# First weights and x in nine smaller transfers, two feature tiles in turn, and a shorter warm-up, in a hybrid decoder block on eight cores

## The chip, the cores and the metric

One Trainium2 chip, all 8 cores. Each core has its own engines (TensorE, VectorE, ScalarE, GpSimd, SyncE) and 16 DMA engines, and in this kernel computes its own 64 of the 512 tokens without exchanging anything with the others. The time is device microseconds of the slowest core, the median over runs.

## The reference

One macaron block over 512 tokens with 16 meta tokens ahead of them, D = 1024, all in float32:

```
h = h + 0.5 * swiglu(rmsnorm(h, norm_ffn1), ffn1_w_gate, ffn1_w_up, ffn1_w_down)     # D_FF = 2816
u = rmsnorm(h, norm_mix)
gq, gk, gv, gr, glr, dq, dk, dv, iq, ik, iw, ga, gb = split_in(u @ w_in)
y_a = gla_mixer(gq, gk, gv, gr, glr, ...)        # gated linear attention, 4 heads
y_b = dsa_mixer(dq, dk, dv, iq, ik, iw, ...)     # sparse attention over the top 128 keys, 8 heads
merged = sigmoid(ga) * (y_a @ w_up_a) + sigmoid(gb) * (y_b @ w_up_b)
h = h + merged @ w_out
h = h + 0.5 * swiglu(rmsnorm(h, norm_ffn2), ...)
return rmsnorm(h, norm_final)[:, 16:]
```

Only the very start matters here: the first products x @ w_gate and x @ w_up of the first swiglu. The factor of rmsnorm that belongs to a token is applied to the products afterwards, so these need only x times the gain norm_ffn1.

## The kernel before, in words

Every core holds a window of 528 tokens as columns: hT is x, transposed, 8 tiles (k = 0 to 7) of 128 features by 528 tokens. The first swiglu runs over all 528 columns. Its weights come as a stream of tiles (STREAM, numbered g): g = 0 is the gate of feature tile 0, g = 1 the up of feature tile 0, g = 2 and 3 those of the next, and so on. The change and the prediction call g = 0, 1, 2, 3 feature tiles 0 to 3, and w0, w1 the weights of the first two. A weight tile is 128 x 1024 floats, 512 KB, the eight k side by side.

Products are exact to about float32: each operand is split into a high part (rounded to the type that TensorE multiplies fast) and a low part (the rest), and three products are summed, high x high, high x low, low x high, each for two halves of 264 tokens. So one feature tile and one k is a set of six matmuls (`chunk_mm`, L744 to L762), and a feature tile is eight sets.

The stage around the change, by engine, each working in its written order:

- SP (L386 to L417) issues the transfers: w0; x in four pieces of two k each (hT, semaphores h_in); w1 after the second piece; w2; five constants on one semaphore (consts2); then the stream, each tile when the slot of the tile three before it is free (`stream`, L362; it waits for w_lo).
- ScalarE (L494 to L508) casts: `hi` (L472) makes the high part wh of a weight tile and counts w_hi; `gained` (L479) makes the high part xh of one k and counts x_hi. It casts w0, x0 to x3, w1, x4, x5, then x6, x7 with the squares of x in between (`first_square`), then w2 and further squares.
- VectorE (L1253 to L1268) makes the low parts: `lo` (L1255) of a weight tile, counting w_lo, `x_low` (L1229) of one k, counting x_lo; then the sum of the squares (`first_add`). From feature tile 3 on, GpSimd makes the weights' low parts (L421).
- TensorE (L810 to L828) first multiplies a constant tile with itself as a warm-up, 36 products which the trace has as 72 instructions of L812; then k = 0 to 3 of feature tile 0, k = 0 to 3 of feature tile 1, and the same for k = 4 to 7. It waits for w_lo of the feature tile and x_lo of each k. Then feature tile 2, with the sum over squares (`few_sums`, L764) after its third set and the spreading of the norm's factor (`spread_few`, L770) after its sixth.

```
            elif g == 0:
                for ks in (range(0, 4), range(4, 8)):
                    chunk_mm(0, KT, xh, xl, (s["x_lo"], 0), ks)
                    chunk_mm(1, KT, xh, xl, None, ks)
```

Far behind, the last stage (the second swiglu's down product, L1211) waits for weights that SP loads into buffers as they come free.

Of the kernel before, what the change touches and what calls it, by code (L numbers as in the profile page):

```python
# [26 lines left out]
ALU = mybir.AluOpType  # L27
# [29 lines left out]
GLR = slice(GLR_ROWS[0], IW_ROW)  # L57
LINE = 592
BANK = 512
WARMUP = 36  # L60
CONSTS = 5
GATE_BANKS = (4, 5, 7)
SPAN, SPANS = 88, NT // 88
# [10 lines left out]
STACK = 32  # L74
U_LOW, P_LOW = slice(STACK, 2 * STACK), slice(2 * STACK, 3 * STACK)
CHUNKS = [(0, META)] + [(META + P * c, P) for c in range(SEQ // P)]

V_FFN1, V_MIX, V_FFN2, V_BLR = 0, 8, 16, 24
V_WLOW, V_XLOW = V_BLR + GH, V_BLR + GH + 1
# [12 lines left out]
G_END = len(STREAM)  # L92
K_OF = [i for n in PARTS for i in range(n)]
RAW, SPLIT = 3, 3

PAIR = [(0, 2, 6)[(_g - G_MISC - 1) % 3] if _g < G_MISC + 3 else (0, 2)[_g - G_MISC - 3] for _g in range(G_END)]

# [37 lines left out]
def build(nc, io):  # L135
    ctx = ExitStack()
    with ctx:
# [184 lines left out]
        def ring_at(name):  # L322
# [2 lines left out]
            return late[s_][:, :] if s_ in late else ring[:, s_, :]  # L325

        names = """vecs_in consts2 biases w_hi w_lo w_used evac x_hi x_lo squared ss_acc ss_sum rms_ok
            few_ok spread rstd_ok eps_ok lvl_cast ones_ok anew zh_ok wz_ok mz_ok ukeep_ok um_ok prm_ok ul_ok prm_in pl_ok gnorm_in
            sig gated gated2 act_hi act_lo line_mm line_ok line_st strip_in uown_g uown_ok u_ok hown_ok iw_mm iw_ok
            z_mm zb_ok iq_ev iqt_mm iqT_ok s_mm s_relu s_acc sum_mm tk tkm mask_ok gq_ev gqt_mm qo_ok softp_ok g_ok  # L330
            b_ok bl_ok ek_ok ke_ok bo_ok lvl_d lvl_e lvl_x qe_e qe_ok lv_mm lv_ok az_ok dq_ev dqt_mm dqT_ok wk_mm
# [2 lines left out]
            m_ok mt_mm mT_ok o_ev ot_mm h2_ok h2_sq x2_ok rms2_mm rms2_ok rstd2_ok f_sig f_t f_act ft_mm ft_ok  # L334
            ring_used fd_mm htok_mm h2tok_ok gfinal_in h3_ok h3_sq fin_mm fin_rms fin_rstd out_ok out_st ko_ok""".split()
        s = {n: sem(n) for n in names}
        h_in = [sem(f"h_in{n}") for n in range(KT // 2)]
        raw_in = [sem(f"raw_in{n}") for n in range(RAW)]
        ring_in = {n: sem(f"ring_in_{n}") for n in [*range(RING), *LATE]}

# [19 lines left out]
        @block.sync  # L360
        def _(sp):
            def stream(g):  # L362
                kind = STREAM[g]
                if kind[0] == "down":
                    _, m, k0, n = kind
                    src, cols = io["w_down1"][m][:, k0 * P:(k0 + n) * P], n * P
                elif kind[0] in ("gate", "up"):
                    src, cols = io["w_up1"][2 * kind[1] + (kind[0] == "up")], KT * P
                else:
                    src, cols = io["w_all"][0 if kind[0] == "misc" else 1 + kind[1]], KT * P  # L370
                if g >= RAW:
                    sp.wait_ge(s["w_lo"], g - RAW + 1)
                sp.dma_start(raw[:, g % RAW, 0:cols], src).then_inc(raw_in[g % RAW], 16)

            def own(name, cut=slice(None)):
                n, cols = LOAD[name], load_cols(name)
                if BEFORE[n] in late_free:
                    sp.wait_ge(*late_free[BEFORE[n]])
                elif BEFORE[n] is not None:
                    sp.wait_ge(*ring_free(LOADS[BEFORE[n]]))  # L380
                if name == LOADS[RING - 1]:
                    sp.wait_ge(s["lvl_cast"], 1)
                sp.dma_start(ring_at(name)[:, 0:cols][:, cut], io["w_own"][n][:, 0:cols][:, cut])\
                  .then_inc(ring_in[SLOT[n]], 16)

            stream(0)  # L386
            for n in range(KT // 2):
                sp.dma_start(hT[:, 2 * n:2 * n + 2, :], io["xT"][:, 2 * n:2 * n + 2, :]).then_inc(h_in[n], 16)
                if n == 1:
                    stream(1)  # L390
            for g in range(2, RAW):
                stream(g)
            for t, name in ((ident, "ident"), (admit, "admit"), (stack, "stack"), (masks, "lvlmask"), (wlr, "w_lr")):
                dst = t[GLR, :] if name == "w_lr" else t[:, :, :] if name == "lvlmask" else t[:, :]
                sp.dma_start(dst, io[name]).then_inc(s["consts2"], 16)
# [24 lines left out]
        def _(pool):  # L420
            def lo(g):  # L421
                cols = STREAM[g][3] * P if STREAM[g][0] == "down" else KT * P
                pool.wait_ge(s["w_hi"], g + 1)
                pool.tensor_tensor(wl[:, g % SPLIT, 0:cols], raw[:, g % RAW, 0:cols], f(wh[:, g % SPLIT, 0:cols]),  # L424
                                   ALU.subtract).then_inc(s["w_lo"], 1)

            pool.memset(mean[:, :], 1.0 / D).then_inc(s["ones_ok"], 1)
            pool.wait_ge(s["w_lo"], SPLIT)
            pool.wait_ge(s["ss_acc"], KT - 1)
            for g in range(SPLIT, G_END):  # L430
                if g == G_MISC + 2:
# [2 lines left out]
                if g == G_MISC + 2:  # L434
# [2 lines left out]

            pool.wait_ge(s["w_used"], G_END)
            pool.tensor_copy(um[:, :, :].rearrange("p k (i t) -> p k i t", i=3),
                             u[:, :, 0:STACK].unsqueeze(2).to_broadcast([P, KT, 3, STACK])).then_inc(s["um_ok"], 1)  # L440
            pool.memset(chunk0[:, :], 1.0).then_inc(s["anew"], 1)
            pool.wait_ge(s["anew"], 1)
            pool.memset(chunk0[:, OWN0:OWN0 + 1], 0.0).then_inc(s["anew"], 1)
            pool.wait_ge(s["tk"], 1)
            pool.memset(prm[:, :, :], 0.0).then_inc(s["prm_ok"], 1)
            pool.tensor_copy(ukeep[:, :, :], u[:, KT // 2:, OWN0:NT]).then_inc(s["ukeep_ok"], 1)

            pool.wait_ge(s["bo_ok"], 1)
            for l, m in enumerate(LEVELS):
# [19 lines left out]
        def _(act):  # L469
# [21 lines left out]

                act.activation(out, mean_square, ACT.Sqrt, bias=eps[:, :]).then_inc(then, 1)

            hi(0)  # L494
            act.wait_ge(s["vecs_in"], 16)
            for m in range(KT):
                if m % 2 == 0:
                    act.wait_ge(h_in[m // 2], 16)
                gained(m, V_FFN1)
                if m == 3:  # L500
                    hi(1)
                elif m in (5, 7):
                    first_square(m // 2 - 2)
            first_square(2)
            hi(2)
            for m in range(3, KT):
# [236 lines left out]
        def _(pe):  # L743
            def chunk_mm(g, kts, x_high, x_low, come=None, ks=None):  # L744

                ks = range(kts) if ks is None else ks
                if 0 in ks:
                    before = [n for n in range(g) if PAIR[n] == PAIR[g]]
                    if before:
                        pe.wait_ge(s["evac"], before[-1] + 1)  # L750
                    pe.wait_ge(s["w_lo"], g + 1)
                b = PAIR[g]
                for k in ks:
                    if come is not None:
                        pe.wait_ge(come[0], come[1] + k + 1)
                    w_h, w_l = (w[:, g % SPLIT, k * P:(k + 1) * P] for w in (wh, wl))
# [56 lines left out]
            for g in range(G_MISC):  # L813
# [9 lines left out]
                    elif m > 1:  # L823
                        chunk_mm(g, n, ah, al)
                elif g == 0:
                    for ks in (range(0, 4), range(4, 8)):
                        chunk_mm(0, KT, xh, xl, (s["x_lo"], 0), ks)
                        chunk_mm(1, KT, xh, xl, None, ks)  # L828
                elif g == 2:
                    chunk_mm(2, KT, xh, xl, None, range(0, 3))  # L830
                    few_sums()
# [123 lines left out]


            pe.wait_ge(s["u_ok"], KT)
            pe.wait_ge(s["um_ok"], 1)
            for i, (c, j) in enumerate((c, j) for c in UTOK_ORDER for j in range(2)):
                t0, n = CHUNKS[c]  # L960
                if i < 3:
# [48 lines left out]
            for t in range(TILES):  # L1010
# [13 lines left out]
                if t < 2:  # L1024
# [1 line left out]
                        pe.wait_ge(s["ut_ok"], 2 * len(CHUNKS))  # L1026
                        pe.wait_ge(s["ul_ok"], 2)
                    own_product(GATE_BANKS[1 + t], (("ga0", "ga1"), ("gb0",))[t], uo, BANK)
            pe.wait_ge(s["ukeep_ok"], 1)
            own_part(GATE_BANKS[2], "gb1", lambda k: ukeep[:, k - KT // 2, :], BANK, 1)  # L1030

            def weighted(m, bank, rows, out):
# [192 lines left out]
        def _(dve):  # L1225
# [27 lines left out]
            dve.memset(eps[:, :], EPS).then_inc(s["eps_ok"], 1)  # L1253

            def lo(g):  # L1255
                dve.wait_ge(s["w_hi"], g + 1)
                dve.tensor_tensor(wl[:, g, :], raw[:, g, :], f(wh[:, g, :]), ALU.subtract).then_inc(s["w_lo"], 1)

            lo(0)
            dve.wait_ge(s["vecs_in"], 16)  # L1260
            for m in range(KT):
                x_low(m, V_FFN1, 0)
                if m == 3:
                    lo(1)
            for m in range(1, KT):
                if m == 4:
                    lo(2)
# [109 lines left out]
            dve.scalar_tensor_tensor(out=zb[:, :, :], in0=zb[:, :, :], scalar=0.0, in1=softp[:, :, :], op0=ALU.min,  # L1377
                                     op1=ALU.subtract).then_inc(s["g_ok"], 1)
            dve.wait_ge(s["g_ok"], 1)
            dve.wait_ge(s["anew"], 2)  # L1380
            for h in range(GH):
                dve.tensor_tensor_scan(zb[:, h, :], chunk0[:, :], zb[:, h, :], 0.0, ALU.mult, ALU.add)\
                   .then_inc(s["b_ok"], 1)
# [45 lines left out]
            for l, m in enumerate(LEVELS):  # L1429
# [5 lines left out]
                if l:  # L1435
# [5 lines left out]
            dve.wait_ge(s["prm_ok"], 1)  # L1441
            dve.wait_ge(s["ap_ok"], 2)
            first_chunk(TILES)
            first_chunk(TILES + 1)
# [190 lines left out]
```

## Time and profile before

| | us |
|---|---|
| median of 3 runs (lowest, highest) | 692.13 (690.41, 693.24) |
| profiled execution | 692.86 |
| its span on the slowest core, core 3 | 691.1 |
| spans of the eight cores | 685.7 to 691.1 |
| TensorE busy in the span | 679.7 (98%) |

All times in the rows are microseconds from the span's start on core 3, unless another core is named. A timeline row has the start, the time it took, the engine, the line of the kernel, the operation, output and inputs, how many like instructions are merged into it (x2, x72), and in brackets the idle time of the engine before it with what ended it. PE is TensorE's multiplying, PEld its loading of weights, DVE is VectorE, ACT ScalarE, POOL GpSimd, SP SyncE; a q behind an engine's name is its sequencer, which also issues DMAs. Ends of matmuls are modelled, so rates are best read from starts.

### The profile page before, as it was taken

Reading aid. Unit: us, or ns where it says so; the run is one execution under the profiler, and the core shown is the slowest. Engines: PE = TensorE matmul, PEld = TensorE weight load, DVE = VectorE, ACT = ScalarE, POOL = GpSimd, SP = SyncE. Lnnn points to the kernel's source line nnn. Section 1 sums busy time; section 2 is a strip of 40 time slices with the busy share of each in tenths; the row PEclk is TensorE's granted clock in tenths of the full one; section 3 lists DMA queues with packets and bytes.
Section 4 is the critical chain, followed back from the end, with each engine's and each line's share of the span. In section 5 each row is a group of like instructions: output and inputs, shape, how many; then the busy total and the mean of one; then the engine's idle time right before and its main releaser. Section 6 shows DMA issues by size and latency. Waiting matters only on the chain.

```text
span 691.1 us, 11515 instructions; the slowest of 8 cores (685.7 to 691.1 us)
## 1 busy us (share of the span) xinstructions
PE 679.7 (98%) x5091; PEld 583.0 (84%) x5091; DVE 272.8 (39%) x348; ACT 210.3 (30%) x328; POOL 189.0 (27%) x132
## 2 busy tenths in 40 slices
PE   9999999999999999999999999999999999999986
PEld 9999999999999999999999998745676877863344
DVE  3553543354235423543364686195454000020101
ACT  4632322322222222222222562217644321111110
POOL 0144523632454245424542452010080000000000
PEclk9999999999999999999999999999999999999998
DMA  8356736733652134213422342559985889599994
GB/s 236 101 138 156 232 91 165 246 93 108 177 175 62 46 109 129 77 54 101 129 77 52 86 136 77 217 168 314 329 292 184 297 286 328 212 313 320 329 341 158
DMA packets 24505, 123.44 MB, mean 179 GB/s; under 512 B 2864, under 2 KB 5680, under 8 KB 19976
## 3 DMA queue, kind: packets, MB, share of 16 engines
q1 hardware_dynamic: 24008, 122.29, 55.8%
q8 instruction: 40, 0.66, 0.4%
q10 hardware_dynamic: 448, 0.43, 0.3%
q14 instruction: 9, 0.07, 0.0%
HBM read 122.42 MB, written 0.28 MB: 178 GB/s over the span
## 4 chain that ended last, share of the span: by engine, by line
PE 89%; DMA 8%; POOL 1%; ACT 1%; DVE 0%; issue 0%; SPq 0%; DVEq 0%; ACTq 0%
PE pb L759 57%; PE pb L796 8%; PE pb L1038 6%; DMA late_bias<-in_w_own 5%; PE pb L1019 4%; DMA raw<-in_w_up 3%; PE pb L1127 2%; PE pb L1211 2%; PE pb L940 1%; PE pb L1090 1%; PE pb L1069 1%; PE pb L1168 1%; POOL wl L424 1%; PE pb L788 1%; PE pb L967 1%; ACT wh L477 1%
## 5 line engine op out<-in xcount | busy, mean ns | idle before, releaser
L424 POOL TENSOR_TENSOR wl<-raw,wh 128x1024 fp32r<-128x1024 f32 (+2 forms) x94 | 170.8, 1821 | 260.8 <-ACT wh L477 231.0
L759 PE MATMUL pb<-xh,wh 128*128 128x264 f32 x784 | 161.0, 286 | 1.8 <-POOL wl L424 1.6
L759 PE MATMUL pb<-xl,wh 128*128 128x264 f32 x784 | 159.9, 285 | 0.0
L759 PE MATMUL pb<-xh,wl 128*128 128x264 f32 x784 | 159.8, 285 | 0.0
L477 ACT ACTIVATE wh<-raw 128x1024 fp32r<-128x1024 f32 (+2 forms) x97 | 80.6, 831 | 258.7 <-PE pb L759 235.5
L759 PEld LDWEIGHTS pb<-xh,wh 128*128 128x128 f32 x784 | 122.0, 188 | 4.0 <-DVE hT L1300 1.6
L759 PEld LDWEIGHTS pb<-xl,wh 128*128 128x128 f32 x784 | 121.6, 188 | 0.0
L759 PEld LDWEIGHTS pb<-xh,wl 128*128 128x128 f32 x784 | 121.5, 189 | 0.0
L759 PE MATMUL pb<-ah,wh 128*128 128x264 f32 x352 | 71.8, 285 | 0.0
L759 PE MATMUL pb<-ah,wl 128*128 128x264 f32 x352 | 71.6, 285 | 0.0
L759 PE MATMUL pb<-al,wh 128*128 128x264 f32 x352 | 71.6, 285 | 0.0
L1300 DVE SCALAR_TENSOR_TENSOR hT<-pb,hT 128x528 f32<-128x528 f32 x48 | 33.6, 707 | 71.7 <-PE pb L759 71.7
L759 PEld LDWEIGHTS pb<-ah,wh 128*128 128x128 f32 x352 | 54.8, 189 | 0.1
L759 PEld LDWEIGHTS pb<-al,wh 128*128 128x128 f32 x352 | 54.6, 188 | 0.0
L759 PEld LDWEIGHTS pb<-ah,wl 128*128 128x128 f32 x352 | 54.5, 188 | 0.0
L1279 DVE TENSOR_TENSOR g<-zg,sg 128x528 f32<-128x528 f32 x22 | 41.3, 1878 | 18.8 <-ACT sg L534 18.8
L1038 PE MATMUL pb<-pT,utok 128*128 128x256 f32 x192 | 44.7, 379 | 0.0
L1288 DVE TENSOR_TENSOR al<-actf,ah 128x528 fp32r<-128x528 f32 x22 | 35.7, 1621 | 19.0 <-ACT ah L538 19.0
L1251 DVE TENSOR_TENSOR zg<-pb,rstd 128x528 f32<-128x528 f32 x22 | 15.6, 708 | 64.1 <-PE pb L759 60.4
L1038 PEld LDWEIGHTS pb<-pT,utok 128*128 128x128 f32 x192 | 34.8, 190 | 4.2
L796 PE MATMUL pb<-ring,u 128*64 128x512 f32 (+1 forms) x176 | 32.5, 519 | 0.0
L1019 PE MATMUL pb<-u,qkT 128*128 128x264 f32 x128 | 29.6, 388 | 0.0
(271 smaller groups left out, 616.0 us busy)
## 6 DMA issues: line engine op xcount, KB each, us to landing
ring<-in_w_own SPq DMA_DIRECT2D x19, 2048.0 KB, 12.8
raw<-in_w_up SPq DMA_DIRECT2D x44, 512.0 KB, 4.9
ring<-in_w_own SPq DMA_DIRECT2D x20, 512.0 KB, 5.5
raw<-in_w_down SPq DMA_DIRECT2D x32, 256.0 KB, 2.7
late_gla<-in_w_own SPq DMA_DIRECT2D x3, 2048.0 KB, 8.5
late_bias<-in_w_own SPq DMA_DIRECT2D x3, 2048.0 KB, 12.0
ring<-in_w_own SPq DMA_DIRECT2D x3, 1536.0 KB, 21.2
late_rows<-in_w_own SPq DMA_DIRECT2D x2, 2048.0 KB, 13.3
```

The costliest lines, as they stand in the source:

```text
L424: pool.tensor_tensor(wl[:, g % SPLIT, 0:cols], raw[:, g % RAW, 0:cols], f(wh[:, g % SPLIT, 0:cols]), ALU.subtract).then_inc(s["w_lo"], 1)
L477: act.activation(wh[:, g % SPLIT, 0:cols], raw[:, g % RAW, 0:cols], ACT.Copy).then_inc(s["w_hi"], 1)
L759: mm = pe.matmul(pb[:, b + i, 0:HALF], w, x[:, k, i * HALF:(i + 1) * HALF], start=k == 0 and n == 0, stop=k == kts - 1 and n == 2)
L796: mm = pe.matmul(pb[g * OWN:(g + 1) * OWN, bank, 0:n], x(k0 + k), ring_at(name)[:, c:c + n], start=k0 + k == 0, stop=k0 + k == KT - 1)
L1019: mm = pe.matmul(pb[:, 2 * (t % 2) + i, 0:HALF], qkT[:, k, t * P:(t + 1) * P], u[:, k, i * HALF:(i + 1) * HALF], start=k == 0, stop=k == K ...
L1038: mm = pe.matmul(out(pb[:, bank, 0:PART]), utok[0:n, c - 1, m * P:(m + 1) * P], rows(pT[0:n, c - 1, :]), start=False, stop=c == len(CHUNKS ...
L1127: mm = pe.matmul(pb[g * OWN:(g + 1) * OWN, bank, 0:PART], x[:, k * OWN:(k + 1) * OWN], ring_at(pair[k // 4])[:, o:o + PART], start=i == 0, ...
L1211: mm = pe.matmul(pb[g * OWN:(g + 1) * OWN, 2 + c, 0:PART], actT[:, order[k], :], ring_at(name)[:, o:o + PART], start=k == 0, stop=k == FT - 1)
L1251: dve.tensor_tensor(two(dst), wide(PAIR[g]), two(rstd[:, :]), ALU.mult).then_inc(s["evac"], 1)
L1279: dve.tensor_tensor(g2[:, :], zg[:, :], sg[:, :], ALU.mult).then_inc(s["gated"], 1)
L1288: dve.tensor_tensor(al[:, k, :], actf[:, :], f(ah[:, k, :]), ALU.subtract).then_inc(s["act_lo"], 1)
L1300: dve.scalar_tensor_tensor(out=two(hT[:, m, :]), in0=wide(PAIR[g]), scalar=0.5, in1=two(hT[:, m, :]), op0=ALU.mult, op1=ALU.add).then_inc( ...
```

## The change

What it does: w0 and w1 are loaded in halves of four k each, and x in five pieces (k = 0; 1; 2 and 3; 4 and 5; 6 and 7), nine transfers in place of six, in a new order. The high and low parts of w0 and w1 are made by halves, and the counters w_hi and w_lo count these halves (w0 first, w0 second, w1 first, w1 second are 1 to 4; every later tile counts one). TensorE takes k = 0 and 1 of feature tile 0, then of feature tile 1, and from k = 2 on the two tiles in turn for every k. The warm-up has 24 products in place of 36. Four semaphores that GpSimd raises are merged into one counter, pool_prep, which counts the same instructions in the same order.

```diff
-WARMUP = 36
+WARMUP = 24
+HALVED = 2
+def split_count(g, half=1):
+    return 2 * g + 1 + half if g < HALVED else g + 1 + HALVED
+X_PIECES = ((0, 1), (1, 1), (2, 2), (4, 2), (6, 2))
+X_PIECE_OF = [n for n, (k0, width) in enumerate(X_PIECES) for _ in range(width)]
...
                 if g >= RAW:
-                    sp.wait_ge(s["w_lo"], g - RAW + 1)
+                    sp.wait_ge(s["w_lo"], split_count(g - RAW))
...
-            stream(0)
-            for n in range(KT // 2):
-                sp.dma_start(hT[:, 2 * n:2 * n + 2, :], io["xT"][:, 2 * n:2 * n + 2, :]).then_inc(h_in[n], 16)
-                if n == 1:
-                    stream(1)
-            for g in range(2, RAW):
+            def x_piece(n):
+                k0, width = X_PIECES[n]
+                sp.dma_start(hT[:, k0:k0 + width, :], io["xT"][:, k0:k0 + width, :]).then_inc(h_in[n], 16)
+
+            def half_tile(g, half):
+                cut = slice(half * 4 * P, (half + 1) * 4 * P)
+                sp.dma_start(raw[:, g, cut], io["w_up1"][g][:, cut]).then_inc((raw_in, raw_in_b)[half][g], 16)
+
+            half_tile(0, 0)
+            x_piece(0)
+            x_piece(1)
+            half_tile(1, 0)
+            x_piece(2)
+            half_tile(0, 1)
+            half_tile(1, 1)
+            x_piece(3)
+            x_piece(4)
+            for g in range(HALVED, RAW):
                 stream(g)
...
-            hi(0)
+            def hi_half(g, half):
+                act.wait_ge((raw_in, raw_in_b)[half][g], 16)
+                cut = slice(half * 4 * P, (half + 1) * 4 * P)
+                act.activation(wh[:, g, cut], raw[:, g, cut], ACT.Copy).then_inc(s["w_hi"], 1)
+
+            def first_gained(k0, n):
+                for m in range(k0, k0 + n):
+                    act.wait_ge(h_in[X_PIECE_OF[m]], 16)
+                    gained(m, V_FFN1)
+
+            hi_half(0, 0)
             act.wait_ge(s["vecs_in"], 16)
-            for m in range(KT):
-                if m % 2 == 0:
-                    act.wait_ge(h_in[m // 2], 16)
-                gained(m, V_FFN1)
-                if m == 3:
-                    hi(1)
-                elif m in (5, 7):
-                    first_square(m // 2 - 2)
+            first_gained(0, 1)
+            hi_half(0, 1)
+            first_gained(1, 1)
+            hi_half(1, 0)
+            first_gained(2, 2)
+            hi_half(1, 1)
+            first_square(0)
+            first_gained(4, 2)
+            first_square(1)
+            first_gained(6, 2)
             first_square(2)
...
-                    pe.wait_ge(s["w_lo"], g + 1)
+                    pe.wait_ge(s["w_lo"], split_count(g, 0 if g < HALVED else 1))
                 b = PAIR[g]
                 for k in ks:
+                    if g < HALVED and k == 4:
+                        pe.wait_ge(s["w_lo"], split_count(g))
...
-                    for ks in (range(0, 4), range(4, 8)):
-                        chunk_mm(0, KT, xh, xl, (s["x_lo"], 0), ks)
-                        chunk_mm(1, KT, xh, xl, None, ks)
+                    chunk_mm(0, KT, xh, xl, (s["x_lo"], 0), range(0, 2))
+                    chunk_mm(1, KT, xh, xl, None, range(0, 2))
+                    for k in range(2, KT):
+                        chunk_mm(0, KT, xh, xl, (s["x_lo"], 0), range(k, k + 1))
+                        chunk_mm(1, KT, xh, xl, None, range(k, k + 1))
...
-            lo(0)
+            def lo_half(g, half):
+                dve.wait_ge(s["w_hi"], split_count(g, half))
+                cut = slice(half * 4 * P, (half + 1) * 4 * P)
+                dve.tensor_tensor(wl[:, g, cut], raw[:, g, cut], f(wh[:, g, cut]), ALU.subtract).then_inc(s["w_lo"], 1)
+
+            def x_lows(k0, n):
+                for m in range(k0, k0 + n):
+                    x_low(m, V_FFN1, 0)
+
+            lo_half(0, 0)
             dve.wait_ge(s["vecs_in"], 16)
-            for m in range(KT):
-                x_low(m, V_FFN1, 0)
-                if m == 3:
-                    lo(1)
+            x_lows(0, 1)
+            lo_half(0, 1)
+            x_lows(1, 1)
+            lo_half(1, 0)
+            x_lows(2, 2)
+            lo_half(1, 1)
+            x_lows(4, 4)
```

## Rows read from the trace of the kernel before

**Rows 1.** Spans and granted clock of the cores, the slowest one.

```profile
core 3: 691.1 us, clock 0.996
```

**Rows 2.** The page, part 4: shares of the chain that ended last, by engine.

```profile
PE 89%; DMA 8%; POOL 1%; ACT 1%; DVE 0%; issue 0%; SPq 0%; DVEq 0%; ACTq 0%
```

**Rows 3.** The chain in order of time, its start: start, us, what.

```profile
2.11 10.54 DMA raw<-in_w_up
...
13.77 1.24 DVE wl L1257
...
15.05 11.23 PE pb L759 x90
```

**Rows 4.** Timeline, TensorE: the warm-up and the first real product.

```profile
0.99 10.95 PE L812 MATMUL pb<-mean 128*128 128x128 f32 x72 [0.99 <-POOL mean L427]
...
11.73 0.48 PE L759 MATMUL pb<-xh,wh 128*128 128x264 f32 x2
```

**Rows 5.** Timeline, ScalarE and VectorE: first casts and low parts.

```profile
6.42 1.06 ACT L477 ACTIVATE wh<-raw 128x1024 fp32r<-128x1024 f32 x1 [3.96 <-DMA raw<-in_w_up]
...
9.97 2.66 ACT L480 ACTIVATE xh<-hT,vecs 128x528 fp32r<-128x528 f32 x4 [2.48 <-DMA hT<-in_xT]
...
16.84 1.36 ACT L480 ACTIVATE xh<-hT,vecs 128x528 fp32r<-128x528 f32 x2
...
10.82 2.81 DVE L1231 SCALAR_TENSOR_TENSOR xl<-hT,vecs,xh 128x528 fp32r<-128x528 f32 x4 [2.08 <-ACT xh L480]
```

**Rows 6.** Timeline: feature tile 2's first pair, few_sums, and the last sum of squares.

```profile
23.92 0.41 PE L759 MATMUL pb<-xh,wh 128*128 128x264 f32 x2
...
26.12 1.03 PE L767 MATMUL pb<-mean,ssum 128*88 128x1 f32 x12
...
24.98 0.71 DVE L1238 TENSOR_TENSOR ssum<-ssum,rstd 128x528 f32<-128x528 f32 x1
```

**Rows 7.** The chain in order of time, the tail's transfer.

```profile
641.72 33.35 DMA late_bias<-in_w_own
```

**Rows 8.** Timeline, SP's issues: x pieces 3 and 4, w2, and tile 3's load.

```profile
3.16 3.08 SPq L388 DMA_DIRECT2D hT<-in_xT  x2
6.28 0.67 SPq L373 DMA_DIRECT2D raw<-in_w_up  x1
6.99 0.63 SPq L395 DMA_DIRECT2D ident<-in_ident  x1
...
10.44 4.91 SPq L373 DMA_DIRECT2D raw<-in_w_up  x2
```

**Rows 9.** The tile hT up to 30 us: durations in ns, min/median/max.

```profile
L480 ACT ACTIVATE xh<-hT,vecs x8: 720/728/738, 10.0 to 17.5; 128x528 fp32r<-128x528 f32 x8
L1231 DVE SCALAR_TENSOR_TENSOR xl<-hT,vecs,xh x8: 762/765/769, 10.8 to 18.3; 128x528 fp32r<-128x528 f32 x8
```

**Rows 10.** Timeline, TensorE: warm-up from 1 to 6.5, and from 9 on.

```profile
0.99 5.82 PE L812 MATMUL pb<-mean 128*128 128x128 f32 x26 [0.99 <-POOL mean L427]
...
8.77 3.18 PE L812 MATMUL pb<-mean 128*128 128x128 f32 x27
```

**Rows 11.** Tail: windows (PEclk 0.50), then L1211 on cores 3, 1 and 4.

```profile
675.70:678.90 3.20, 3.20 (x18) 1.85 (x16) 0.00 (x0) 0.00 (x0) 0.00 (x0) 0.50 0.93 369
...
675.12 5.36 PE L1211 MATMUL pb<-late_bias,actT 128*64 128x256 f32 x32 [2.50 <-DMA late_bias<-in_w_own]
680.47 3.67 PE L1211 MATMUL pb<-ring,actT 128*64 128x256 f32 x32
...
672.00 3.67 PE L1211 MATMUL pb<-late_bias,actT 128*64 128x256 f32 x32 [2.82 <-DMA late_bias<-in_w_own]
...
669.94 3.67 PE L1211 MATMUL pb<-late_bias,actT 128*64 128x256 f32 x32 [1.92 <-DMA late_bias<-in_w_own]
```

**Rows 12.** DMA issues from 6.2 to 10.3 us: size, median us to landing.

```profile
raw<-in_w_up SPq DMA_DIRECT2D x1, 512.0 KB, 11.9
...
ident<-in_ident SPq DMA_DIRECT2D x1, 64.0 KB, 10.3
```

More of the change, by code:

```diff
@@ L76 @@
 CHUNKS = [(0, META)] + [(META + P * c, P) for c in range(SEQ // P)]
+UM_COPIED, SCAN_ONES, PRM_ZEROED, UKEEP_COPIED = 1, 3, 4, 5
 V_FFN1, V_MIX, V_FFN2, V_BLR = 0, 8, 16, 24
@@ L327, in build @@
         names = """vecs_in consts2 biases w_hi w_lo w_used evac x_hi x_lo squared ss_acc ss_sum rms_ok
-            few_ok spread rstd_ok eps_ok lvl_cast ones_ok anew zh_ok wz_ok mz_ok ukeep_ok um_ok prm_ok ul_ok prm_in pl_ok gnorm_in
+            few_ok spread rstd_ok eps_ok lvl_cast ones_ok pool_prep zh_ok wz_ok mz_ok ul_ok prm_in pl_ok gnorm_in
             sig gated gated2 act_hi act_lo line_mm line_ok line_st strip_in uown_g uown_ok u_ok hown_ok iw_mm iw_ok
@@ L336, in build @@
         s = {n: sem(n) for n in names}
-        h_in = [sem(f"h_in{n}") for n in range(KT // 2)]
+        h_in = [sem(f"h_in{n}") for n in range(len(X_PIECES))]
+        raw_in_b = [sem(f"raw_in_b{n}") for n in range(HALVED)]
         raw_in = [sem(f"raw_in{n}") for n in range(RAW)]
@@ L422, in lo @@
                 cols = STREAM[g][3] * P if STREAM[g][0] == "down" else KT * P
-                pool.wait_ge(s["w_hi"], g + 1)
+                pool.wait_ge(s["w_hi"], split_count(g))
                 pool.tensor_tensor(wl[:, g % SPLIT, 0:cols], raw[:, g % RAW, 0:cols], f(wh[:, g % SPLIT, 0:cols]),
@@ L427, in _ @@
             pool.memset(mean[:, :], 1.0 / D).then_inc(s["ones_ok"], 1)
-            pool.wait_ge(s["w_lo"], SPLIT)
+            pool.wait_ge(s["w_lo"], split_count(SPLIT - 1))
             pool.wait_ge(s["ss_acc"], KT - 1)
@@ L439, in _ @@
             pool.tensor_copy(um[:, :, :].rearrange("p k (i t) -> p k i t", i=3),
[L440 to L443, printed above, removed]
+                             u[:, :, 0:STACK].unsqueeze(2).to_broadcast([P, KT, 3, STACK])).then_inc(s["pool_prep"], 1)
+            pool.memset(chunk0[:, :], 1.0).then_inc(s["pool_prep"], 1)
+            pool.wait_ge(s["pool_prep"], UM_COPIED + 1)
+            pool.memset(chunk0[:, OWN0:OWN0 + 1], 0.0).then_inc(s["pool_prep"], 1)
             pool.wait_ge(s["tk"], 1)
-            pool.memset(prm[:, :, :], 0.0).then_inc(s["prm_ok"], 1)
-            pool.tensor_copy(ukeep[:, :, :], u[:, KT // 2:, OWN0:NT]).then_inc(s["ukeep_ok"], 1)
+            pool.memset(prm[:, :, :], 0.0).then_inc(s["pool_prep"], 1)
+            pool.tensor_copy(ukeep[:, :, :], u[:, KT // 2:, OWN0:NT]).then_inc(s["pool_prep"], 1)
             pool.wait_ge(s["bo_ok"], 1)
@@ L957, in _ @@
             pe.wait_ge(s["u_ok"], KT)
-            pe.wait_ge(s["um_ok"], 1)
+            pe.wait_ge(s["pool_prep"], UM_COPIED)
             for i, (c, j) in enumerate((c, j) for c in UTOK_ORDER for j in range(2)):
@@ L1028, in _ @@
                     own_product(GATE_BANKS[1 + t], (("ga0", "ga1"), ("gb0",))[t], uo, BANK)
-            pe.wait_ge(s["ukeep_ok"], 1)
+            pe.wait_ge(s["pool_prep"], UKEEP_COPIED)
             own_part(GATE_BANKS[2], "gb1", lambda k: ukeep[:, k - KT // 2, :], BANK, 1)
@@ L1255, in lo @@
             def lo(g):
-                dve.wait_ge(s["w_hi"], g + 1)
+                dve.wait_ge(s["w_hi"], split_count(g))
                 dve.tensor_tensor(wl[:, g, :], raw[:, g, :], f(wh[:, g, :]), ALU.subtract).then_inc(s["w_lo"], 1)
-            lo(0)
-            dve.wait_ge(s["vecs_in"], 16)
-            for m in range(KT):
-                x_low(m, V_FFN1, 0)
-                if m == 3:
-                    lo(1)
+            def lo_half(g, half):
[6 more added lines that the diff above has]
+            lo_half(0, 0)
+            dve.wait_ge(s["vecs_in"], 16)
+            x_lows(0, 1)
[5 more added lines that the diff above has]
+            x_lows(4, 4)
             for m in range(1, KT):
@@ L1379, in _ @@
             dve.wait_ge(s["g_ok"], 1)
-            dve.wait_ge(s["anew"], 2)
+            dve.wait_ge(s["pool_prep"], SCAN_ONES)
             for h in range(GH):
@@ L1440, in _ @@
                                 pb[:, 6, NL * OWN:(NL + 2) * OWN].rearrange("p (i t) -> p i t", i=2)).then_inc(s["lv_ok"], 1)
-            dve.wait_ge(s["prm_ok"], 1)
+            dve.wait_ge(s["pool_prep"], PRM_ZEROED)
             dve.wait_ge(s["ap_ok"], 2)
```

## The prediction

> **What bounds it now.** I read the spans of the cores first [rows 1], then the shares of the chain that ended last [rows 2]. TensorE carries 89% of that chain and DMA 8%, so a gain elsewhere counts only where TensorE waits for it. The change is in the first 25 us, and the start of the chain [rows 3] shows what is decided there: the second weight tile lands at 12.65 us, is cast and split by 15.01, and from 15.05 TensorE runs without a pause into the sum of squares at 26.28. Ahead of that, TensorE works through 72 warm-up instructions (36 products of two) from 0.99 us, and its first real product starts at 11.73 [rows 4]. Two things end together there: the last warm-up, and the low half of x tile 0, which the row of VectorE has at 10.82 plus 0.77 [rows 5]. Its last wait in this stage is the one for feature tile 1's low half, which ends at 15.01. Feature tile 2 starts at 23.92 [rows 6]. The nine pairs from there to 26.12 are three sets of six products, 0.733 us each; tiles 0 and 1 are 16 sets, 11.7 us.
>
> So the stage is one number: when feature tile 2 starts. From there on the kernel is unchanged, and TensorE is its bound. The tail waits for DMA, but the transfer that ends it was released by TensorE at 641.72 [rows 7], so I carry a shift of the start to the end one to one.
>
> **The change, part by part.** Per core the bytes are the same, 3.2 MB of x and weights. What moves is the order, and the order differs between the queue and the engines. SP issues: w0 first half (256 KB), x0, x1 (264 KB each), w1 first half (256), x2-3 (528), **w0 second half**, w1 second half, x4-5, x6-7. ScalarE casts: w0 first half, x0, **w0 second half**, x1, w1 first half, x2. VectorE has the same order, as one counter w_lo counts the halves 1 to 4. Both run in order, so x1, w1's first half and x2-3, all landed, stand behind a cast that waits for the sixth transfer. TensorE does x0 with tile 0 (six products) and then waits for x_lo to count 2.
>
> *When the sixth transfer lands (T).* It ends 1824 KB into the queue. Before, 1568 KB (w0, x0-1, x2-3) had landed by 11.25, as four x casts run back to back from 9.97 with 0.64 between them [rows 5], and 2080 KB at 12.65 [rows 3]. The place is midway: T = 11.95, with ends 11.25 and 12.65. Smaller pieces don't change this much: the sixth transfer before was held up in issue until the first landed (SP's 3.08 us for two [rows 8]), and half-size pieces leave the queue as full in number, with 1.8 MB issued ahead of that point.
>
> *From T to the end of tile 1.* Half a cast is an estimate of 0.6 us (between half of 1.06 and the whole [rows 5]); then x1's cast 0.73 and its low half 0.77 [rows 9], and 0.05 for the steps between: x1's product at T + 2.15 = 14.1. w1's first half is split at T + 2.7, in time for x0 with tile 1. Fifteen sets remain, 11.0 us, and everything else arrives ahead of them: x6-7 lands at 16.8 as before (same bytes ahead; cast from 16.84 [rows 5]). Feature tile 2 starts at 11.95 + 2.15 + 11.0 = 25.1 in place of 23.92: **1.2 us later**, between +0.5 and +1.9 by T's ends.
>
> *Warm-up.* Twelve products fewer are 24 instructions, at 3.18 us for 27 [rows 10] 0.118 us each, 2.8 in sum: the warm-up ends at 8.9, not 11.7. The first six real products follow (w0's first half and x0 are 520 KB, and 512 KB had landed by 6.4 [rows 5]; 1.6 us of cast and split fit before 8.9). They end at 9.65. TensorE then has nothing until 14.1: **4.4 us idle**, where this core had no pause over 0.4 in the stage.
>
> *The clock.* Until about 6.5 us the warm-up instructions come every 0.224 us (26 in 5.82), after that every 0.118 [rows 10]: the lower level, 1.2 GHz, and then 2.4 GHz. What an idle stretch does to it stands in the tail: after 2.50 us of waiting the granted clock is 0.50, 1.2 GHz, from 675.7 to 678.9, and 32 products take 5.36 us in place of 3.67 [rows 11], 1.69 more. Over the eight cores, six of the eight waits of 2.4 to 3.3 us in this line were followed by such a slow set (core 1's 2.82 is one of the two that were not); none of the five waits between 1.0 and 1.9 was (core 4's 1.92 is the longest). 4.4 us is longer than all of them. Part of the low stretch may fall into the wait, so I take 1.5, with 0 and 1.7 as ends: **+1.5 us**. The shorter warm-up by itself costs nothing, as the clock is up by 6.5.
>
> *What costs nothing.* ScalarE and VectorE get two more instructions each (about 0.3 us in sum per engine). The sum of squares is then complete at about T + 14.6 = 26.6, and TensorE asks for it three sets into tile 2, at 27.3 (before 25.7 against 26.12 [rows 6]); were this cover gone, the lateness would go to the sum one to one. SP has nine issues where it had six, up to 1 us each; tile 2's weights and the constants queue behind the same bytes. Tile 3's load now waits for both halves of w0, 13.3 in place of 10.44 [rows 8]; what is issued ahead keeps the DMA engines busy beyond that, and TensorE wants it after 33. POOL's marks are merged into one counter in the same order, no work.
>
> *A rule against the trace.* T rests on transfers landing in the order of issue. The rows have x0-1, x2-3 and w1 so, but tile 2's weights, issued at 6.28, take 11.9 us (18.2) and the ident constant behind them 10.3 from 6.99 (17.3) [rows 8, 12]: about 1 us out of order, though five constants share one mark. Taken for T that is within its lower end. The Trainium skill, "DMA: Bandwidth & Descriptors", section "Queues, rings and completion order", says that completion is not FIFO per issuing engine; by that rule w0's second half could be there with the first pieces, and the sum would be -2.6 (next part), not +2.7.
>
> **The sum**: +1.2 + 1.5 = +2.7 us. The profiled execution took 692.86, 1.8 over its span; the three runs' median, 692.13, lies 0.7 below it. On the median: **694.8**.
>
> **Rivals.**
> - *No fall of the clock.* As two of the eight waits of the tail. Only the late w0 half counts: +1.2, 693.3.
> - *No wait at all* (ends on the other side, faster). If w0's second half lands early, out of order, ScalarE is never held; from T below 10.8 tile 2 starts earlier than before. The limit is then x6-7: 16.8 + 0.73 + 0.77 + 0.1 = 18.4, and four sets, 2.9: 21.3, so -2.6 and 689.5. Against it: x0-1, x2-3 and w1 landed in the order of issue, on 12.65 for the last.
> - *A longer low clock* (slower by over 0.5%). After the wait the clock may stay low as long as at the start, 5.5 us from 0.99 to 6.5, not 3.2 as in the tail. At 0.224 for 0.118 a product, 0.47 of such a stretch is lost: 5.5 x 0.47 = 2.6, so +3.8 and 695.9; with T at its upper end 696.6. For it: the start shows such a stretch with TensorE busy throughout. Against it: in the tail the second set after the wait was back at 3.67. It decides from a low stretch of 4.9 us on (2.3 us lost, +3.5 in sum).
>
> **How the numbers follow.** 0.5% is 3.5 us, about what a measurement of this kernel can tell from no change. Forecast 0.58 (own range 693.6 to 695.7), no fall 0.17, no wait 0.08, longer low clock 0.17. Range for 8 in 10: from 691.6 (no fall at T's lower end, 692.6, and 1 us for the scatter of three runs, 690.4 to 693.2) to 696.7; it leaves out the case without a wait. Slower by over 0.5% (above 695.6): 0.10 of the longer low clock and 0.08 of the forecast's upper end, 0.18. Faster by over 0.5% (below 688.7): 0.03, from the case without a wait, as -2.6 alone is not enough. Within 0.5%: 0.79.
>
> **What the profile after would show.** Right: six products of tile 0 at about 9, then TensorE idle until about 14 with ScalarE's second half cast starting near 12, its wait ended by the DMA of raw; products at double distance for some 3 us after; few_sums (26.12 now) at 27 to 29. Wrong: products running on through 10 to 14 us, few_sums before 26, or a slow tail or middle that is not a shift. No fall shows as products 0.12 us apart from 14 on, as now.

## The result and the profile after

The changed kernel took 696.39 us (median of four runs, 695.95 to 697.11) beside 692.52 for the kernel before (by now four runs), which is +3.9 us. The ratio of the means is 1.0062, 95% interval 1.0045 to 1.0079, or +4.3 us (3.1 to 5.5). Some executions of any of these kernels run at a lower clock on some cores and take several per cent longer; the medians below are over all executions, the ratios over those without this. The profiled execution took 697.11; its span was 695.3 on core 4, and the eight spans were 689.8 to 695.3 (before 685.7 to 691.1).

The page, part 1, shows no share that has changed: TensorE was busy in 98% of the span before, too.

```profile
PE 679.2 (98%) x5067; PEld 582.1 (84%) x5067; DVE 272.4 (39%) x350; ACT 210.3 (30%) x330; POOL 188.6 (27%) x132
```

The start of the chain that ended last, core 4 (start, us, what), answers to [rows 3].

```profile
3.06 9.60 DMA raw<-in_w_up
...
12.69 0.64 ACT wh L524
...
13.35 0.69 DVE wl L1306
14.04 0.72 DVE xl L1274
...
14.80 15.21 PE pb L800 x108
30.01 0.86 PE pb L808 x12
```

The start is still decided by a transfer of weights, but by another one: where [rows 3] have w1 as a whole, this is w0's second half, the sixth issue. Behind it stand a half cast, a half low part, the low part of x1, and then TensorE. The timeline of ScalarE shows who stood behind it.

```profile
4.26 0.63 ACT L524 ACTIVATE wh<-raw 128x512 fp32r<-128x512 f32 x1 [1.78 <-DMA raw<-in_w_up]
5.38 0.73 ACT L506 ACTIVATE xh<-hT,vecs 128x528 fp32r<-128x528 f32 x1 [0.49 <-DMA hT<-in_xT]
12.69 0.63 ACT L524 ACTIVATE wh<-raw 128x512 fp32r<-128x512 f32 x1 [6.58 <-DMA raw<-in_w_up]
13.23 0.72 ACT L506 ACTIVATE xh<-hT,vecs 128x528 fp32r<-128x528 f32 x1
```

The third row waited 6.58 us for its transfer. x1, the fourth row's input, had landed at 6.6 on this core by its issue and time to landing, w1's first half at 8.6 and x2-3 at 11.1: all three lay behind the waiting cast. TensorE's timeline has the six products of x0, the pause, and then pairs at two distances.

```profile
8.33 0.49 PE L800 MATMUL pb<-xh,wh 128*128 128x264 f32 x2
...
8.90 0.40 PE L800 MATMUL pb<-xh,wl 128*128 128x264 f32 x2
14.80 0.81 PE L800 MATMUL pb<-xh,wh 128*128 128x264 f32 x2 [5.50 <-DVE xl L1274]
...
17.61 0.64 PE L800 MATMUL pb<-xh,wh 128*128 128x264 f32 x2
18.05 0.64 PE L800 MATMUL pb<-xl,wh 128*128 128x264 f32 x2
...
27.66 0.41 PE L800 MATMUL pb<-xh,wh 128*128 128x264 f32 x2
...
29.85 1.03 PE L808 MATMUL pb<-mean,ssum 128*88 128x1 f32 x12
```

Pairs come every 0.44 us until 18.9, and 0.24 after that. Feature tile 2 starts at 27.66 and few_sums at 29.85 (core 3 before: 23.92 and 26.12, [rows 6]). Windows of the same core (the last three columns are the granted clock, DMA share and GB/s) show why:

```profile
12.10:14.70 2.60, 0.00 (x0) 0.00 (x0) 1.35 (x3) 2.01 (x4) 0.00 (x0) 0.50 1.00 349
14.80:18.70 3.90, 3.90 (x17) 3.90 (x18) 3.78 (x6) 3.90 (x8) 0.00 (x0) 0.50 0.98 310
18.90:27.60 8.70, 8.70 (x74) 8.70 (x73) 7.37 (x10) 5.48 (x10) 0.00 (x0) 1.00 0.31 109
```

The clock is at 0.50, that is 1.2 GHz, in the second half of the pause and for 4 us of work behind it. All eight cores have such a stretch, 6.8 us long on seven of them and 3.4 on core 3, and on each it begins before the 7th product.

Since cores differ by 2 us in when their first data land, one core is a poor witness. This table has means over the eight cores of each kernel's profile, in us from the core's start; the 7th product is the first that needs more than x0, and "to the end" runs from the start of feature tile 3.

| | before | after |
|---|---|---|
| warm-up, last start | 10.93 | 8.44 |
| first product | 11.44 | 9.03 |
| 7th product | 12.25 | 14.50 |
| feature tile 2 | 23.48 | 27.41 |
| feature tile 3 | 31.75 | 35.67 |
| from there to the end | 657.18 | 657.11 |

The whole loss, +3.93, is there when feature tile 2 starts, and it agrees with the +3.9 of the medians. How far such numbers carry is shown by a second profile of the kernel before (e9 below): it has 23.15, 31.45 and 655.41 in the last three rows. Differences of 0.3 us at feature tiles 2 and 3, and of nearly 2 us behind them, are therefore scatter, and that 657.18 and 657.11 agree to 0.07 is luck. What shows the carry better is the shift of the same product in both kernels: 3.9 us at 61 us, 4.2 at 606, ahead of the tail.

### The profile page after: what moved, and what is told of

Read it like the earlier page. It is cut to its first block, busy times and chain, and to the rows that moved or that the text cites. A ratio compares the mean times of both kernels' runs of the same rounds, so it can differ in the third digit from the quotient of the medians.

```text
span 695.3 us, 11475 instructions; the slowest of 8 cores (689.8 to 695.3 us)
## 1 busy us (share of the span) xinstructions
PE 679.2 (98%) x5067; PEld 582.1 (84%) x5067; DVE 272.4 (39%) x350; ACT 210.3 (30%) x330; POOL 188.6 (27%) x132
## 4 chain that ended last, share of the span: by engine, by line
PE 91%; DMA 7%; ACT 1%; POOL 0%; DVE 0%; SPq 0%; issue 0%; DVEq 0%; ACTq 0%
PE pb L800 59%; PE pb L837 9%; PE pb L1081 6%; DMA ring<-in_w_own 5%; PE pb L1062 4%; DMA raw<-in_w_up 2%; PE pb L1170 2%; PE pb L1254 1%; PE pb L983 1%; PE pb L1133 1%; PE pb L1112 1%; PE pb L1211 1%; PE pb L829 1%; PE pb L1010 1%; PE pb L927 1%; PE pb L1077 1%
## 5 line engine op out<-in xcount | busy, mean ns | idle before, releaser
L503 ACT ACTIVATE wh<-raw 128x1024 fp32r<-128x1024 f32 (+2 forms) x95 | 78.6, 827 | 256.6 <-PE pb L800 238.5
L1335 DVE TENSOR_TENSOR g<-zg,sg 128x528 f32<-128x528 f32 x22 | 42.9, 1950 | 18.9 <-ACT sg L573 18.9
## 6 DMA issues: line engine op xcount, KB each, us to landing
ring<-in_w_own SPq DMA_DIRECT2D x19, 2048.0 KB, 11.7
```

The source lines that it names most:

```text
L503: act.activation(wh[:, g % SPLIT, 0:cols], raw[:, g % RAW, 0:cols], ACT.Copy).then_inc(s["w_hi"], 1)
L1335: dve.tensor_tensor(g2[:, :], zg[:, :], sg[:, :], ALU.mult).then_inc(s["gated"], 1)
```

## The experiments

My theory was the one of the prediction: w0's second half is cast second but transferred sixth, in-order engines hold landed data behind it, and the long pause brings the clock down. The rivals were the small pieces themselves and the short warm-up. Each kernel ran against the kernel before on the same chip (e9 and e10 on another chip than the rest); gaps in the diffs are other lines of the same block.

**e1_queue_order.** The changed kernel with one issue of SP moved.

```diff
             x_piece(0)
+            half_tile(0, 1)
             x_piece(1)
             half_tile(1, 0)
             x_piece(2)
-            half_tile(0, 1)
             half_tile(1, 1)
```

> The changed kernel with one transfer moved: the second half of w0 is issued third, between x0 and x1, so that the queue has the order in which ScalarE casts. Theory (order): the changed kernel loses its time because ScalarE and VectorE wait for the sixth transfer (12.67 us on core 4) with landed work behind them; TensorE then idles 5.5 us and its clock falls. Here w0's second half lands near 6.6 us (where 784 KB had landed), x1's low half is ready near 10.2, and few_sums starts near 25 to 26 instead of 29.85: 692 to 693, 4 us under the changed kernel. x2 and x3 then land last of the first half and leave pauses of 1 to 1.5 us, so the clock may still fall on some cores (up to 1.7 us more). Rival (small pieces): the smaller transfers make all data late, whatever the order; then it stays within 0.7 us of 696.4 and few_sums stays past 29. Rival (warm-up): the 12 warm-up products that are gone cost the time; then it also stays at 696.

Measured: 693.29 beside 692.53, ratio 0.9998 [0.9984, 1.0012]. On the mean of the cores the 7th product starts at 10.92 (after 14.50) and feature tile 2 at 23.22 (27.41). On the slowest core, 7, ScalarE has the half early (the first row) and then waits 2.19 us for x1 itself:

```profile
7.30 0.63 ACT L524 ACTIVATE wh<-raw 128x512 fp32r<-128x512 f32 x1 [1.38 <-DMA raw<-in_w_up]
10.12 0.73 ACT L506 ACTIVATE xh<-hT,vecs 128x528 fp32r<-128x528 f32 x1 [2.19 <-DMA hT<-in_xT]
```

Pieces, TensorE's alternation of the two tiles and 24 warm-ups were all still there, so none of them makes the loss without the order; with one line of order changed it is gone. Three cores still had a low clock (0 and 5 for 3.4 us, 7 for 6.8), each after a wait of 2.7 to 2.8 us.

**e2_engine_order.** The reverse: the queue stays, the engines take the queue's order (VectorE like ScalarE, and the counter with it).

```diff
-    return 2 * g + 1 + half if g < HALVED else g + 1 + HALVED
+    return g + 1 + 2 * half if g < HALVED else g + 1 + HALVED
...
-            first_gained(0, 1)
-            hi_half(0, 1)
-            first_gained(1, 1)
+            first_gained(0, 2)
             hi_half(1, 0)
             first_gained(2, 2)
+            hi_half(0, 1)
             hi_half(1, 1)
```

> The changed kernel with the queue as it is and the engines' order put to the queue's: ScalarE and VectorE take w0 first half, x0, x1, w1 first half, x2, x3, w0 second half, w1 second half; the counters count in that order. Theory (order): x0 and x1 with tile 0 run from 8.5 on, tile 1 from 10 to 11.8, then x2 from about 13 and on without a pause; few_sums near 24.2 (feature tile 2 at 22, bound by x6 and x7, which land at 15.7 to 17.5), the clock stays up: 691, 1.5 us under the kernel before and 5.4 under the changed one. Rival (small pieces) and rival (warm-up): 696, few_sums past 29.

Measured: 692.27, ratio 0.9989 [0.9977, 1.0001]. The 7th product is at 10.47, feature tile 2 at 22.99 and not 22; the clock did not stay up everywhere, as core 6 had 6.8 us at 0.50 and started tile 2 at 25.83. The order is confirmed from the other side, but half a microsecond at tile 2 is all that the finer start gains (0.2 against e9), and that is given back at once, as core 0's TensorE shows:

```profile
22.78 0.41 PE L799 MATMUL pb<-xh,wh 128*128 128x264 f32 x2
...
24.72 0.41 PE L799 MATMUL pb<-xh,wl 128*128 128x264 f32 x2
25.66 1.10 PE L807 MATMUL pb<-mean,ssum 128*88 128x1 f32 x12 [0.53 <-DVE ssum L1280]
```

The sum of squares now comes too late for few_sums. Seven of eight cores lose 0.67 to 0.76 there, and feature tile 3 starts at 31.96, no earlier than before (31.75).

**e6_later_half.** The dose: the changed kernel with w0's second half issued two places later, so that it ends 2608 KB into the queue and not 1824.

```diff
             x_piece(2)
-            half_tile(0, 1)
             half_tile(1, 1)
             x_piece(3)
+            half_tile(0, 1)
             x_piece(4)
```

> The changed kernel with the second half of w0 issued two places later still, behind w1's second half and x4-5 (the eighth transfer, 2608 KB into the queue), the engines' order as it is. Theory (order): ScalarE's wait ends where 2608 KB landed in the changed kernel, 14 to 15 us in place of 12.4, and everything behind it moves by that: few_sums 2 us later, near 31.5, with the clock low after the wait as long as now or up to 1 us more or less of loss: 698 to 699. Rivals (small pieces, warm-up, or a fixed cost of the clock alone): no change from 696.4, within 0.5.

Measured: 700.30, ratio 1.0093 [1.0078, 1.0107]. The half lands at 15.03 on the mean, 2.67 later than in the changed kernel, and the 7th product moves by the same 2.67, to 17.17; feature tile 2 moves to 29.85, 2.4 later. The slowest core's ScalarE waited for the half, and TensorE for ScalarE and VectorE:

```profile
14.77 0.63 ACT L524 ACTIVATE wh<-raw 128x512 fp32r<-128x512 f32 x1 [8.81 <-DMA raw<-in_w_up]
15.31 0.72 ACT L506 ACTIVATE xh<-hT,vecs 128x528 fp32r<-128x528 f32 x1
```

```profile
16.89 0.81 PE L800 MATMUL pb<-xh,wh 128*128 128x264 f32 x2 [8.14 <-DVE xl L1274]
```

**e3_warm44.** The changed kernel with a warm-up that lasts through most of the wait: the clock term by itself.

```diff
-WARMUP = 24
+WARMUP = 44
```

> The changed kernel with 44 warm-up products in place of 24, nothing else: the warm-up ends near 12.7 us, x0's six products follow, and the wait for x1 (14.8) shrinks from 5.5 to about 1 us, so that the clock should stay up, while the data come no earlier. Theory (clock on top of order): few_sums falls from 29.6 to about 27.8 (T + 13.15 + 2.2 with T = 12.4): 694.6, 1.8 us under the changed kernel and 2 over the kernel before. If the clock has no part: 696.4 as it is. If all of the loss is the clock, and the order none: 692.5.

Measured: 695.15, ratio 1.0026 [1.0015, 1.0036]; no core had a low clock in this stage. The pause is filled, the wait is not gone: the 7th product is at 14.71. From there to feature tile 2 (25.75) it takes 11.04 on the mean, where after took 27.41 - 14.50 = 12.91. The clock therefore costs 1.9 us. Core 6's windows have the same work at full clock:

```profile
12.90:15.30 2.40, 2.40 (x22) 2.40 (x22) 2.40 (x5) 2.40 (x6) 0.00 (x0) 1.00 0.95 310
15.40:26.30 10.90, 10.90 (x92) 10.90 (x91) 9.78 (x14) 8.97 (x15) 0.00 (x0) 1.00 0.54 170
```

**e4_before_warm24.** The kernel before with the short warm-up alone.

```diff
-WARMUP = 36
+WARMUP = 24
```

> The kernel before with 24 warm-up products in place of 36, nothing else. The warm-up ends near 8.4 to 9 us; x0's low half is ready at 9 to 10 on the cores where x lands early (8 us) and at 11.6 where it lands late (10 us). Theory: the shorter warm-up costs nothing by itself where the pause stays under 2 us (those cores gain up to 1 us, as there the warm-up was what the first product waited for); where it is 2.5 to 3 us the clock may fall and cost up to 1.7. On the slowest core 691.5 to 694. Rival (warm-up): the 12 products that are gone explain most of the changed kernel's loss: 695 to 696.

Measured: 692.31, ratio 0.9997 [0.9984, 1.0010]. The first product starts earlier (10.36 for 11.44), feature tile 2 does not (23.44 for 23.48). Core 4's TensorE shows where the gain goes, into the wait for the second weight tile that [rows 3] end in:

```profile
9.56 0.48 PE L759 MATMUL pb<-xh,wh 128*128 128x264 f32 x2 [1.24 <-DVE xl L1231]
...
14.53 0.51 PE L759 MATMUL pb<-xh,wh 128*128 128x264 f32 x2 [1.39 <-DVE wl L1257]
```

On cores 0, 1 and 7 the clock fell for 3.4 us as well. The shorter warm-up alone is worth nothing measurable.

**e5_pieces_only.** The nine transfers and the halved casts of the change in the byte order, the engine order and with the warm-up of the kernel before; TensorE's order is the old one too.

```diff
-WARMUP = 24
+WARMUP = 36
...
             half_tile(0, 0)
+            half_tile(0, 1)
             x_piece(0)
             x_piece(1)
-            half_tile(1, 0)
             x_piece(2)
-            half_tile(0, 1)
+            half_tile(1, 0)
             half_tile(1, 1)
```

> The nine smaller transfers alone: w0 and w1 in halves and x in five pieces, but issued in the byte order of the kernel before (w0, x0 to x3, w1, x4 to x7), with the order of work on ScalarE, VectorE and TensorE and the 36 warm-up products of the kernel before; the casts stay by halves. Theory (order): small pieces cost nothing, few_sums at 25 to 26.5 as before, the time within 0.15% of the kernel before. Rival (small pieces): the data land about 1 us later than by the same bytes in six transfers (in the changed kernel the sixth transfer landed at 12.4 in the mean of the cores where the places of the kernel before give 11.35), so few_sums comes 0.7 to 1 us later and the time is 693.3 to 693.6.

Measured: 695.13 beside 693.71, ratio 1.0020 [1.0006, 1.0035]. The first 2080 KB had landed at 13.16 on the mean, where the kernel before had them at 12.13. Feature tile 2 (23.34) doesn't show it, few_sums does (0.36 of wait on the mean), and tile 3 starts at 32.03.

**e10_halves_no_pieces** takes the pieces out of e5 again and leaves the halved casts, to tell the transfers from the instructions; **e9_before_again** is the kernel before with no edit, profiled in one execution (690.1 us), for a second set of landings.

```diff
-X_PIECES = ((0, 1), (1, 1), (2, 2), (4, 2), (6, 2))
+X_PIECES = ((0, 2), (2, 2), (4, 2), (6, 2))
...
-            half_tile(0, 0)
-            half_tile(0, 1)
+            stream(0)
             x_piece(0)
             x_piece(1)
-            x_piece(2)
-            half_tile(1, 0)
-            half_tile(1, 1)
+            stream(1)
+            x_piece(2)
             x_piece(3)
-            x_piece(4)
```

> The run with the nine transfers in the byte order of the kernel before, with those put together again to six (w0, x in four pairs, w1 whole); the casts and counters stay by halves, the order of the engines and the 36 warm-up products are those of the kernel before. If the small pieces cause the later landings: 2080 KB land near 12.1 us in the mean of the cores again (13.2 with pieces), and feature tile 2 starts at 23.3 to 23.6. If the 0.2% of the run with pieces comes from the pieces: within 0.1% of the kernel before. If it comes from the casts by halves or the merged counters: 0.2% slower here too.

> The kernel before, unchanged, for a second profile of its landings: 1568 KB (w0, x0 to x3) at 10.6 us and 2080 KB (w1 too) at 12.1 in the mean of the eight cores, as in the first profile and in the run with 24 warm-up products (11.9). If the later landings with small pieces (11.05 and 13.2 us for the same places) were only a difference from run to run, this one should show some cores' means as late as that.

Measured for e10: 692.27 beside 692.26, ratio 0.9999 [0.9986, 1.0013]; 2080 KB landed at 11.85, feature tile 3 starts at 31.42. e9 has 11.74. Both ran on another chip than e5, but e4, with whole transfers on e5's chip, has 11.88. So the later landing belongs to the cutting into pieces. Windows from 6 to 10 us, e5 and then e9 (core 0 and core 4 of each):

```profile
6.00:10.00 4.00, 4.00 (x38) 4.00 (x37) 1.16 (x2) 1.19 (x2) 0.00 (x0) 1.00 0.93 237
...
6.00:10.00 4.00, 4.00 (x38) 4.00 (x38) 2.11 (x4) 1.57 (x3) 0.00 (x0) 1.00 0.94 236
```

```profile
6.00:10.00 4.00, 4.00 (x37) 4.00 (x36) 1.10 (x2) 1.18 (x2) 0.00 (x0) 1.00 0.96 274
...
6.00:10.00 4.00, 4.00 (x39) 4.00 (x38) 1.23 (x1) 1.58 (x2) 0.00 (x0) 1.00 0.98 263
```

The DMA engines are almost as busy with the pieces (0.93 for 0.96 on the mean) and move less: 227 GB/s per core on the mean of eight (209 to 237) against 267 in e9 (242 to 287), 266 in e10 and 263 in e4. From 10 to 14 us, when e5 moves w1 in halves, it is 313 (e5), 314 (e9) and 307 (e10). This lower rate is not general, though: from 6 to 10 us the first profile of the kernel before has 243, and the changed kernel, in pieces, 261. Another part shows in the bytes of all transfers that the core's DMA engines had moved when the 2080 KB were there, on the mean: 2570 to 2610 KB in the four profiles with whole transfers, 2730 in e5 and 2840 in the changed kernel. With the pieces, more bytes of later transfers went along first. Which of the two counts for more, and whether the pieces' rows or their number makes it, was not tried.

**e7_order_late_sums** is e2 with few_sums behind the fourth set of feature tile 2, not the third, and **e8_order_late_sums_w32** is e7 with 32 warm-up products: a search for a version that beats both.

```diff
-                    chunk_mm(2, KT, xh, xl, None, range(0, 3))
+                    chunk_mm(2, KT, xh, xl, None, range(0, 4))
                     few_sums()
-                    chunk_mm(2, KT, xh, xl, None, range(3, 6))
+                    chunk_mm(2, KT, xh, xl, None, range(4, 6))
```

> The kernel with the engines' order put to the queue's, and few_sums moved one set later in feature tile 2 (after its fourth set, the spreading stays after the sixth). In the run with the engines' order alone TensorE waited 0.67 to 0.76 us at few_sums on seven of the eight cores for the sum of the squares. Theory: that wait took part of the gain; here it goes, feature tile 3 starts 0.7 us earlier: 691.4 to 691.8. If the sum of squares only moves its wait to the spreading or to the norm of tile 0, the time is that of the run with the engines' order, 692.0 to 692.3.

> The same with 32 warm-up products in place of 24, which end 0.9 us later on every core (16 instructions of 0.112 less). In the run with the engines' order one core whose w0 landed late (6.3 us) idled from 8.0 to 10.5 and fell to 1.2 GHz until 18.1, with few_sums 2 us behind the other cores. Theory (clock): the longer warm-up closes that pause to 1.6 us and no core falls; the slowest core gains up to 1 us over the run with 24, 690.8 to 691.5. If the warm-up has no part: as the run with 24, or up to 0.5 us more where x0 is ready ahead of its end.

Measured: e7 693.05, ratio 0.9992 [0.9979, 1.0005]; e8 693.99, 1.0008 [0.9995, 1.0020]. In e7 nothing waits at few_sums any more and feature tile 3 starts at 31.26, 0.7 earlier than in e2, 0.5 earlier than in the first profile of the kernel before and 0.2 earlier than in e9. That much can't be told from no change in the time. Core 1 still had a low clock for 3.4 us. In e8 no core had a low clock, and tile 3 was at 31.53: the warm-up's length gains nothing either. No version here is faster than the kernel before by more than its interval.

## Why the prediction was off

The mechanism was the one forecast, at the place forecast; the loss was 3.9 us where the sum had 2.7. Its first term, +1.2 for the late half, came out at +2.1 (27.41 - 1.87 for the clock - 23.48), its second, +1.5 for the clock, at +1.9. On the means the loss splits like this. By the landings before (1568 KB at 10.57, 2080 KB at 12.13) 1824 KB are there at 11.35, an estimate midway; with +2.15 and 11.0 feature tile 2 would start at 24.5, **+1.0 for the order**. The half landed at 12.36, **+1.0 for the pieces** (1.3 by e9's landings). The rest, 12.91 - 11.04, is **+1.9 for the clock**. The sum is 3.9. The three are not independent: where the order makes no long wait, with the same pieces and the same 24 warm-ups, the time is that of the kernel before within its interval (e1, e2). That 696.4 lies between the 695.9 and 696.6 of the rival with the longer low clock is a coincidence: that rival had 2.6 for the clock.

- **"When the sixth transfer lands": the step that failed.** The order was right, T was not. I put "smaller pieces don't change this much" and took T = 11.95 from the landings of whole transfers on core 3 (11.35 on the mean). e5 against e10 shows that the same bytes in smaller pieces land 13.16 - 11.85 = 1.3 us later, and after has T = 12.36 on the mean (11.90 to 12.74, my upper end was 12.65); e5's sixth transfer, also 1824 KB into the queue, lands at 12.41. The term for the pieces was put at nothing on an argument about how many transfers are queued; it measured 1.0 us. What in the pieces makes it stays open, as said under e10.
- **"From T to the end of tile 1": held.** T + 2.15 gives 14.51 and the trace has 14.50; 15 sets at 0.733 are 11.0, and e3 has 11.04 with the clock up.
- **"Warm-up" and "the shorter warm-up by itself costs nothing": held.** The last warm-up starts at 8.44 on the mean, the pause ahead of the 7th product is 4.5 us on the mean (4.4 forecast) and 5.5 on core 4, and e4 shows no loss.
- **"The clock": right in kind, mis-sized.** 1.9 in place of 1.5, above my end of 1.7, which came from the tail's stretch at the lower level, 3.2 us as I read it and 3.4 in full. The low stretch was 6.8 us on seven cores. This is the condition of the rival with the longer low clock (4.9 us or more), but not its price of 2.6: that was worked out with TensorE busy throughout, while here the stretch began in the pause. On core 4 it lasts from 11.96 to 18.79, of which 3.99 us are work; times 0.47 that is 1.9. (Read from starts, the warm-up's two rates are 0.213 and 0.112 us, not 0.224 and 0.118, which are spans over counts; the share lost stays 0.47.)
- **"What costs nothing": held** in after. few_sums follows the last pair ahead of it by the usual 0.25 there, as it moved with feature tile 2. It is the first thing to be late where tile 2 isn't (e1, e2).
- **"A rule against the trace": the row decided.** On each of the eight cores the nine transfers landed in the order of their issue, so w0's second half was never early, and the rival without a wait fell. The Trainium skill, "DMA: Bandwidth & Descriptors", section "Queues, rings and completion order", says that completion is not FIFO per issuing engine; among these nine the trace shows none of that, while behind them it agrees: the ident constant lands, by the mark it shares with four others, 0.9 to 2.1 us before w2's tile, though issued behind it, and the next constant, admit, does so too.
- **The carry to the end, one to one: held within scatter.** 657.18 and 657.11 from feature tile 3 on, with 655.41 in e9.

Two more points. I summed on core 3 alone, where x lands late; on cores 1, 2, 4 and 6 the kernel before had feature tile 2 at 22.8 to 23.0, not 23.92. Means over the cores make the order's term 1.0 and not 1.2. And with +0.4% as the likeliest, an error of 1.2 us was enough to cross 0.5%: the chance of 0.18 for that side was too small for a sum of which one term was bounded, not measured.

Open stays a part of e5's +1.4 us (interval 0.4 to 2.4). 0.3 to 0.6 of it is there when feature tile 3 starts; the rest lies later in its one profile, between 52 and 128 us and in the tail, where its transfers are the same as before. That is within the interval, and no run here separates it from scatter.

## What to carry to other kernels

When a load is cut into pieces, write the order of the queue and the order of each in-order consumer side by side: the first consumer whose input is late in the queue holds everything landed behind it, and the loss grows with the distance between its two places (2.67 us of landing gave 2.4 in e6). Price the pieces themselves as well, by landings of the same number of bytes, and a pause of TensorE twice: once as idle time, once as the work that runs at the lower clock behind it. And before starting a stage earlier, look which side result it overtakes; here TensorE then waited 0.7 us for the sum of squares on seven of eight cores.

## What I had not expected of the hardware

- Transfers of 256 and 264 KB in place of 512 and 528 KB made the first 2080 KB land later, on the means of the cores: 11.7 to 12.1 us in the four profiles with whole transfers, 13.0 to 13.6 in the seven profiles with pieces in which it was read. In e5 the DMA engines showed about the same busy share and some 15% fewer bytes between 6 and 10 us than in e4, e9 and e10; the changed kernel did not (261 GB/s).
- The granted clock fell to 0.50 ahead of the 7th product and stayed there for 6.8 us on seven cores, twice the stretch of the tail before (3.4, of which [rows 11] show 3.2), although TensorE had work again after 1.4 to 3.6 us of it.
- The length of a pause did not settle whether the clock falls: in e4 core 1 fell to the lower level after a wait of 1.83 us (1.3 us after its work had begun again), core 5 did not after 2.25.
